# Attention caches loaded as whole key rows, and tile 0's one-hot groups placed earlier and closer

### What does this kernel compute?

```python
ka_all = jnp.concatenate([ca_k, ak], axis=1)   # cache (8, 128, 8, 64) per branch, keys and values
...
oa = lax.map(lambda a: _dsa_one(...), (aq, ka_all, va_all, iq, ika_all, iw))
ob = lax.map(lambda a: _band_one(a[0], a[1], a[2], pos, kpos_b, rel_bias), (bq, kb_all, vb_all))
merged = ga * (oa @ w_br_a) + gb * (ob @ w_br_b)
x = x + merged @ w_out
# _peer: top-16 of the sums of two top-16 lists, per head
ue = u[e]
ve = v[e]
a = jax.nn.gelu(jnp.einsum('nhkd,nd->nhk', ue, hx))
y = jnp.einsum('nhk,nhkd->nd', g * a, ve)
```

### What does the change do?

Each cache tensor is loaded in four pieces of two streams with all 512 columns of a key, into one buffer of 4096 columns that all four tensors use in turn. Keys of a pair are transposed from there; the place of the transposed keys moves to columns 0 to 2047. In the sample tile branch B's scores, softmax and values come somewhat later. Tile 0's one-hot groups begin at place 42.5 and come 2.3 to a place.

```diff
@@ -106,8 +106,8 @@
                  heads_b=11.5, score_b=[12], soft_b=13.5, values_b=[16, 16.5, 16.5, 17],
                  gates=[10, 12, 13.5, 14.5], gate_copy=[10.5, 12.5, 14, 15], branch=[17.5, 18.5], merge=20, out=[20.5, 22], scale=24, h2=24.5)
 SAMPLE_AT = dict(index_heads=5.5, heads_a=12, index=16.5, select=21, score_a=[21.5, 22.5, 23.5, 24], soft_a=26,
-                 values_a=[27.5, 28, 28.5, 29.5], heads_b=26.5, score_b=[29.5, 31, 32.5, 33.5], soft_b=36.5,
-                 values_b=[39, 39.5, 40.5, 41], gates=[34, 35, 38, 41], gate_copy=[37.5, 37.5, 38.5, 41.5],
+                 values_a=[27.5, 28, 28.5, 29.5], heads_b=26.5, score_b=[31.5, 32.5, 33.5, 34.5], soft_b=37,
+                 values_b=[39.5, 40, 40.5, 41], gates=[34, 35, 38.5, 41], gate_copy=[38, 38, 39, 41.5],
                  branch=[44.5, 46.5], merge=48, out=[49.5, 51.5], scale=53.5, h2=55)
 AT = dict(first=FIRST_AT, second=SECOND_AT, sample=SAMPLE_AT)
 
@@ -133,7 +133,7 @@
 SOFT_ENDS = [24, 48]
 
 
-DENSE = [(35, 44, 1.8), (64, 64.5, 4)]
+DENSE = [(35, 42.5, 2.3), (64, 64.5, 4)]
 
 
 ORDER = [[28, 29, 30, 31] + list(range(4, 8)) + list(range(12, 20)) + list(range(4)) + list(range(8, 12)) + [20, 21, 27] + list(range(22, 27)),
@@ -235,14 +235,13 @@
         rbias = part(0, HEADS * 257).rearrange("p (h k) -> p h k", h=HEADS)
         gates_first = part(0, 2048)
         tmp_late = part(0, 2048)
-        raw = part(0, 2048).rearrange("p (s b c) -> p s b c", s=2, b=STREAMS)
         kT = [chunks(part(2048 + 1024 * n, 1024), PAIRS) for n in range(2)]
-        kcT = part(2048, 2048).rearrange("p (s b c) -> p s b c", s=2, b=STREAMS)
+        kcT = part(0, 2048).rearrange("p (s b c) -> p s b c", s=2, b=STREAMS)
         hT_first = chunks(part(4096, 1024), DC)
         v_first = [part(5120 + 512 * n, 512) for n in range(2)]
         cikT = part(4096, 1024).rearrange("p (b c) -> p b c", b=STREAMS)
 
-        vc = part(4096, 2048).rearrange("p (s b c) -> p s b c", s=2, b=STREAMS)
+        cached = part(2048, 4096).rearrange("p (b c) -> p b c", b=STREAMS)
         hT_second = chunks(part(6144, 1024), DC)
         h2T_first = chunks(part(7168, 1024), DC)
         QM = 9 * P
@@ -510,21 +509,18 @@
                         sp.dma_start(bias[:, kind, 4 * odd:4 * odd + 4, :], src).then_inc(S("bias_in"), 16)
                 load_bias(new_bias[:, :, :], NEW, 255, "new_bias_in")
 
-            def cache_load(what, n):
-
-                br, hp = divmod(n, PAIRS)
-                src = i[f"cache_{'ab'[br]}_{what}"][0].rearrange("b k h d -> k b (h d)")[:, :, hp * P:hp * P + P]
-                if n >= 2:
-
-                    b2, hp2 = divmod(n - 2, PAIRS)
-                    if what == "k":
-                        sp.wait_ge(to(C, "transposed"), batch(C, "cache", b2, hp2, 1) + 1)
-                    elif n < 6:
-                        sp.wait_ge(to(C, "pv_done"), b2 * PAIRS + hp2 + 1)
+            def cache_load(n, pairs=range(PAIRS)):
+
+                src = i["cache_" + ("a_k", "a_v", "b_k", "b_v")[n]][0].rearrange("b k h d -> k b (h d)")
+                for m in pairs:
+                    if n == 0:
+                        sp.wait_ge(*[(to(B, "logits_done"), 2), (to(B, "logits_done"), 2), (to(C, "index_done"), 1),
+                                     (to(B, "pv_done"), 2 * PAIRS)][m])
+                    elif n == 2:
+                        sp.wait_ge(to(C, "pv_done"), PAIRS)
                     else:
-                        sp.wait_ge(to(C, "transposed"), batch(C, "cache", 1, hp, 1) + 1)
-                dst = raw if what == "k" or n >= 6 else vc
-                sp.dma_start(dst[:, n % 2], src).then_inc(S(f"{what}cache_in{n % 2}"), 16)
+                        sp.wait_ge(to(C, "transposed"), batch(C, "cache", n // 2, PAIRS - 1, 1) + 1)
+                    sp.dma_start(cached[:, 2 * m:2 * m + 2, :], src[:, 2 * m:2 * m + 2, :]).then_inc(S("cache_in"), 16)
 
             for name in ("bq", "bk"):
                 weights("first", name)
@@ -554,40 +550,25 @@
 
             for name in ("gate2", "gate3", "br_a"):
                 weights("second", name)
-            sp.wait_ge(to(GL, "heads_ready"), 4)
-            cache_load("k", 0)
-            cache_load("k", 1)
+            cache_load(0, [0, 1])
             weights("second", "br_b")
 
             sp.wait_ge(to(B, "logits_read"), 2)
             load_bias(bias[:, 1], P, 127, "sample_bias_in")
-            for name in ("out0", "out1"):
-                weights("second", name)
-
-            sp.wait_ge(to(B, "pv_done"), 2 * PAIRS)
-            sp.wait_ge(to(C, "index_done"), 1)
-            cache_load("v", 0)
-            cache_load("v", 1)
-            cache_load("k", 2)
-            cache_load("k", 3)
+            cache_load(0, [3])
+            weights("second", "out0")
+            weights("second", "out1")
+            cache_load(0, [2])
             weights("second", "pq0")
             weights("second", "pq1")
-            cache_load("k", 4)
-            cache_load("k", 5)
+            cache_load(1)
             weights("second", "pq2")
-            cache_load("v", 2)
-            cache_load("v", 3)
             weights("second", "pq3")
-            cache_load("v", 4)
-            cache_load("v", 5)
-            cache_load("k", 6)
-            weights("sample", "gate0")
-            cache_load("k", 7)
-            for name in ("gate1", "gate2", "gate3"):
+            cache_load(2)
+            for name in ("gate0", "gate1", "gate2"):
                 weights("sample", name)
-                if name == "gate1":
-                    cache_load("v", 6)
-                    cache_load("v", 7)
+            cache_load(3)
+            weights("sample", "gate3")
 
             weights("sample", "br_a")
             sp.wait_ge(to(C, "gate_done"), 4)
@@ -829,7 +810,7 @@
                             yield at["score_" + ab][hp]
                             n = br * PAIRS + hp
                             if n == 0:
-                                act.wait_ge(to(B, "logits_done"), 2)
+                                act.wait_ge(to(GL, "heads_ready"), 4)
                             for half in range(2):
 
                                 waits = [("sample_pair_scored", n - 1)] if n >= 2 else []
@@ -957,11 +938,9 @@
                         act.wait_ge(to(B, "score_done"), 4)
                         act.wait_ge(S("state_stored"), 16 * 15)
                     elif t == 0 and first == 4 * TOKENS:
-                        act.wait_ge(to(C, "pair_scored"), 2 * PAIRS)
+                        act.wait_ge(to(C, "pv_done"), 2 * PAIRS)
                     elif t == 0 and first == 12 * TOKENS:
                         act.wait_ge(to(C, "logits_read"), 2)
-                    elif t == 0 and first == 0:
-                        act.wait_ge(to(C, "pv_done"), 2 * PAIRS)
                     elif t == 0 and first == 22 * TOKENS:
                         act.wait_ge(to(C, "merged_ready"), 1)
                     elif t and g == 0:
@@ -1143,9 +1122,9 @@
                     n = br * PAIRS + hp
                     if L is C:
                         yield AT["sample"]["score_" + "ab"[br]][hp]
-                        pe.wait_ge(S(f"kcache_in{n % 2}"), 16 * (n // 2 + 1))
+                        pe.wait_ge(S("cache_in"), 64 * (2 * br + 1))
                         for half in range(2):
-                            transposes(C, ("cache", br, hp, half), [raw[:, n % 2, b]
+                            transposes(C, ("cache", br, hp, half), [cached[:, b, hp * P:hp * P + P]
                                                                     for b in range(4 * half, 4 * half + 4)])
                         pe.wait_ge(to(C, "transposes_copied"), batch(C, "cache", br, hp, 1) + 1)
                         pe.wait_ge(S("qm_ready"), n + 1)
@@ -1184,9 +1163,8 @@
                                                         for j in range(nk)])
                     pe.wait_ge(to(L, "transposes_copied"), batch(L, "prob", br, hp) + 1)
                     n = br * PAIRS + hp
-                    cached = vc if n < 6 else raw
                     if L is C:
-                        pe.wait_ge(S(f"vcache_in{n % 2}"), 16 * (n // 2 + 1))
+                        pe.wait_ge(S("cache_in"), 64 * (2 * br + 2))
                     for odd in range(2):
                         out = bank[HD * odd:HD * odd + HD, hp * P:hp * P + P]
                         vcols = slice(hp * P + HD * odd, hp * P + HD * odd + HD)
@@ -1203,7 +1181,8 @@
                         for odd in range(2):
                             out = bank[HD * odd:HD * odd + HD, hp * P + b * NEW:hp * P + b * NEW + NEW]
                             p0 = odd * 2 * P + b * NEW
-                            ins = pe.matmul(out, cached[:, n % 2, b, HD * odd:HD * odd + HD], probT[:, hp % 2, p0:p0 + NEW],
+                            ins = pe.matmul(out, cached[:, b, hp * P + HD * odd:hp * P + HD * odd + HD],
+                                            probT[:, hp % 2, p0:p0 + NEW],
```

### Where does the old version spend its time?

The page is one execution under the profiler, slowest core; times in us unless marked ns, Lnnn a source line. Parts: engine busy times, 40 slices in busy tenths (PEclk is TensorE's granted clock), DMA queues, the critical chain, the costliest instruction groups (busy, mean ns, idle before and its releaser), DMA issues.

```text
span 1309.3 us, 12979 instructions
## 1 busy us (share of the span) xinstructions
PE 1086.3 (83%) x4321; PEld 725.8 (55%) x4321; DVE 952.7 (73%) x2063; ACT 318.5 (24%) x844; POOL 665.7 (51%) x570
## 2 busy tenths in 40 slices
PE   6899999897768668564787737799999999999997
PEld 3344673443334567332456736666666666666665
DVE  3621288987699798996887999988966566666666
ACT  1332123232411212031556539920000000000000
POOL 2200058357465665566687565567644554444442
PEclk9999998998979879686887977789999999999999
DMA  9986589859999999999999987789999999999998
GB/s 334 359 304 228 208 307 363 335 204 381 354 372 340 393 331 382 375 382 349 369 375 328 367 314 248 231 309 405 401 410 410 409 410 409 410 409 409 409 409 332
DMA packets 167348, 460.63 MB, mean 352 GB/s; under 512 B 14913, under 2 KB 36849, under 8 KB 167025
## 3 DMA queue, kind: packets, MB, share of 16 engines
q0 software_dynamic: 74784, 271.66, 54.7%
q1 hardware_dynamic: 92496, 188.14, 38.8%
HBM read 453.41 MB, written 6.34 MB: 351 GB/s over the span
## 4 chain that ended last, share of the span: by engine, by line
DMA 39%; PE 25%; DVE 17%; ACT 8%; POOL 4%; SPq 4%; issue 3%; DVEq 0%; ACTq 0%; POOLq 0%
DMA rows_ring<-in_peer_v,expert 16%; DMA rows_ring<-in_peer_u,expert 13%; DVE rows_ring L1748 7%; PE accumA L1062 5%; POOL rows_ring L711 4%; PE accumB L1062 3%; DMA ring<-in_w_in 3%; ACT hot L997 3%; DVE x L1753 2%; PE accumB L1083 2%; PE wide L1310 2%; DMA arena<-in_cache_b_k 2%; PE wide L1222 2%; DMA arena<-in_w_out 2%; ACT arena L744 2%
## 5 line engine op out<-in xcount | busy, mean ns | idle before, releaser
L711 POOL DMA_INDIRECT rows_ring<-in_peer_u,expert x384 | 497.3, 1295 | 335.6 <-DVE dots L1748 240.6
L1748 DVE CUSTOM_DVE_ANT_0 rows_ring<-rows_ring,arena 128x1024 f32<-128x1024 f32 x384 | 459.6, 1224 | 119.3 <-DMA rows_ring<-in_peer_u,expert 116.5
L1362 PE MATMUL wide<-ring,arena 128*128 128x512 f32 x1024 | 441.9, 594 | 0.7 <-issue 0.7
L1362 PEld LDWEIGHTS wide<-ring,arena 128*128 128x128 f32 x1024 | 302.4, 296 | 139.8 <-issue 4.0
L1753 DVE SCALAR_TENSOR_TENSOR x<-rows_ring,dots,x 128x1024 f32<-128x1024 f32 x128 | 164.4, 1285 | 94.3 <-DMA rows_ring<-in_peer_v,expert 93.7
L711 POOL DMA_INDIRECT rows_ring<-in_peer_v,expert x128 | 125.7, 982 | 136.9 <-DVE x L1753 126.5
L1034 PE MATMUL transB<-ident,arena 128*128 128x128 f32 x165 | 31.1, 315 | 45.5 <-ACT arena L744 17.0
L744 ACT ACTIVATE arena<-transB 128x512 f32<-128x512 f32 (+2 forms) x44 | 24.7, 564 | 126.6 <-PE transB L1034 126.6
L1034 PEld LDWEIGHTS transB<-ident,arena 128*128 128x128 f32 x165 | 21.2, 159 | 53.7 <-ACT arena L744 19.6
L1347 PE MATMUL accumA<-arena,hot 128*128 128x128 f32 x128 | 23.0, 337 | 28.6 <-ACT arena L1000 18.4
L1062 PE MATMUL accumA<-ring,arena 128*128 128x512 f32 (+1 forms) x96 | 41.7, 593 | 5.2 <-DMA ring<-in_w_in 3.2
(11 more groups left out here) (297 smaller groups left out, 1410.1 us busy)
## 6 DMA issues: line engine op xcount, KB each, us to landing
ring<-in_peer_v SPq DMA_DIRECT2D x128, 512.0 KB, 6.8
arena<-in_w_in SPq DMA_DIRECT2D x15, 2048.0 KB, 15.7
ring<-in_w_in SPq DMA_DIRECT2D x9, 2048.0 KB
arena<-in_w_pq SPq DMA_DIRECT2D x7, 2048.0 KB, 17.4
ring<-in_w_pq SPq DMA_DIRECT2D x5, 2048.0 KB
arena<-in_w_out SPq DMA_DIRECT2D x4, 2048.0 KB, 14.3
arena<-in_w_br_a SPq DMA_DIRECT2D x3, 2048.0 KB, 13.2
ring<-in_w_br_b SPq DMA_DIRECT2D x3, 2048.0 KB
```

The lines of the kernel that those rows point to most:

```text
L711: pool.indirect_dma_start(rowbuf[:, n % ROWS, :], None, u_rows if n < U_ROWS else v_rows, index).then_inc(S(f"rows{n % ROWS}"), 16)
L1362: return pe.matmul(wide[:, 2 * t + half, :], dense[t][:, :, b], vblock[:, b % VBLOCKS, half * 512:half * 512 + 512], start=b == 0, stop=b ...
L1748: v.tensor_tensor_reduce(row, row, h2[:, t, :], 1.0, 0.0, ALU.mult, ALU.add, dots[:, t, k:k + 1]).then_inc(S("row_used"), 1)
```

### How fast was the old version?

| what | us |
|---|---|
| median of 3 runs | 1313.95 |
| profiled execution, its own time | 1311.09 |
| its span | 1309.3 |
| TensorE busy | 1086.3 (83%) |
| VectorE busy | 952.7 (73%) |
| GpSimd busy | 665.7 (51%) |
| ScalarE busy | 318.5 (24%) |
| data moved | 460.63 MB, mean 352 GB/s |

### What did the forecast say?

DMA engines were taken to bound 340 to 740 us, DVE close behind. Gains of 7, 2 and 2 us made 11, plus 3 for a high before-median: 1300 us, 8 times in 10 between 1285 and 1314.

### Did it help?

Slower: a run takes 1.2% more time than it did.

The changed kernel takes 1321.09 us (median of 4 runs, 1317.89 to 1330.99), the kernel before 1310.2 us beside it (median of 4). One of the four executions of the kernel before took 2206.62 us; it counts in that median but not in the ratio, which rests on the other three (1306.39, 1306.46 and 1313.95 us). The ratio is 1.012, 95% interval [1.0072, 1.0167]: the change makes the kernel slower by about 1.2%, within the 2% band. The profiled execution took 1318.02 us, its span is 1316.2 us (1309.3 before).

The account below looks back on a forecast made before the run.

Parts of the forecast that it names:

- shorter DMA time: About 340 to 740 us: 16,384 cache packets of 512 B become 4,096 of 2 KB, saving 17 to 6 us, 7 counted.
- a load hidden behind later places: Branch B's cached keys, 28.94 us of the chain in one load: later score places should hide 2 MB, about 2 us.
- the one-hot groups: Tile 0's groups end near place 56, not 61: some seven DVE compares leave the DVE-bound stretch, 3 us, 2 after ACT.
- A further 3 us: Allowance in the whole kernel's time: 3 us for a before-median at the upper end of its near pair of runs.
- The way to the other side: Two 2 MB loads of some 18 us exposed in TensorE's order, DVE and rows stalled: near 1335 us; over 2% slower 0.06.

### Why was the prediction wrong?

The forecast was a gain of 11 us from three terms (7 from shorter DMA time, 2 from a load hidden behind later places, 2 from the one-hot groups). None of it showed, and the changed kernel came out 1.2% slower, ratio 1.012 [1.0072, 1.0167]. A further 3 us were set aside for a median of the kernel before that stood high (1313.95 us then, 1310.2 after one more execution); that was right.

The main cause is a stall of VectorE: it waits 8.31 and 4.86 us, 13.2 in all, for TensorE to score the first two head pairs of the sample's branch B, and VectorE is also the engine that consumes the expert rows. It has two makers. The larger is the load of branch B's cached keys, which in the one shared buffer can only be issued when branch A's values are used up. The other is the move of the score places behind most of the last query products. With the keys loaded early (and branch A's values taken with wrong cached rows) the ratio to the kernel before fell from 1.012 to 1.003 [1.0, 1.0061]; with the score places back where they were as well it was 1.0007 [0.9984, 1.003], and the wait was 0.4 us.

- **The load of branch B's keys.** This is the step that cost most. The chain of waits before lay 28.94 us in one such load, and the forecast counted a gain of 2 us for hiding it behind later places. That link cost VectorE nothing in the old trace: the two pairs that it next needed were scored earlier, and the late load was for the fourth pair, which only the softmax three places on waits for (1.23 us). After the change the load in question is that of the first pair. It is issued at 496.6 us, lands at 513.9, and VectorE has stood since 513.7 for a pair that is scored at 521.9.
- **The later places.** They were counted as pure shelter. They also moved the first pair behind query products that it had stood ahead of, and the second behind the last of them and two ScalarE table loads of 1.28 us. With these places alone in the old kernel VectorE waited 3.98 and 5.25 us, and the kernel was 0.36% slower (ratio 1.0036 [1.001, 1.0062]). TensorE does not run level with VectorE there: in the changed kernel it was at branch A's last values, place 29.5, at 495.5 us, when VectorE had begun expert row 124, place 31 (four rows are one place). A place says where in an engine's own order a piece stands, not when it runs. The page "PSUM — Partial Sum Buffer" of the Trainium skill, section "Engine vs sequencer instructions", says that the queues of VectorE, ScalarE and GpSimd are strictly first in, first out; the trace agrees, in that full row buffers lay behind an 8.31 us wait.
- **What bounds the stage.** The forecast said that the DMA engines bound 340 to 740 us, with VectorE close behind, and counted 7 of 11 us of saved DMA time as gain at the end. The saving itself came: queue 1's share times the span fell from 508.0 us (38.8% of 1309.3) to 498.8 us (37.9% of 1316.2), 9.2 us, within the forecast 6 to 17. The gain did not. The kernel with branch B's keys loaded early and the score places back has all the long packets and only 0.4 us of the stall, and its ratio of 1.0007 [0.9984, 1.003] allows a gain of some 2 us where the three terms together promised 11. Nor did the rows ahead of the stall get faster: rows 88 to 128 took 94.3 us before and 96.0 after, 3.10 of them a new wait for a pair of branch A, and 92.7 us with three quarters of the small packets put back. What set the pace of the rows in that stretch, if not the DMA time, no run isolates; VectorE was busy for 78.6 of the 94.3 us. The page "DMA: Bandwidth & Descriptors" of the Trainium skill, section "Specifications", puts the least transfer for line rate at 512 B, by which nothing was to be had in the packets. The trace differs on that: packet by packet, queue 1 of the kernel before took 29.5 ns on average for 512 B and 89.2 ns for 2 KB, so four small packets cost about a third more than one large.
- **The one-hot groups.** Seven compares of 0.69 us are 4.8 us; the forecast counted 3 for moving them out of the stretch that VectorE bounds, and 2 after what ScalarE might take back. With the groups moved alone in the old kernel the ratio was 0.9988 [0.9959, 1.0018]: no loss, and a gain of that size neither shown nor excluded. In the changed kernel their first compare waited 7.53 us for ScalarE, which stood behind a late gate product of TensorE; nothing in the forecast has that wait. It was 6.07 us in the kernel that measured 1.0007 as well, so it is not the 1.2%.
- **The way to the other side.** It was named with its mechanism, a whole-tensor load exposed in TensorE's order with VectorE and the rows behind it, but given two loads and some 1335 us. One load was exposed, and only in part; branch A's keys held TensorE another 2.23 us. The forecast had the right mechanism as its rival and the wrong one in its sum.

Still open: the stall and the time do not go in proportion. Waits of 8.9 and 9.2 us came with ratios of 1.003 and 1.0036, 13.2 us with 1.012, and 19.2 us with 1.0141. The stage after the stall gives part of it back, and not the same part in each kernel: with the places alone, row 136 is 5.8 us late and row 168 only 0.9; in the changed kernel it is 12.2 and 8.9. Between rows 168 and 192, where the wait of 7.53 us lies, the changed kernel falls 1.3 us further behind and the one with the places alone catches up 1.8, so that wait may be a part of the difference. Moving the scores 1.5 places further took all of the stall away and still measured 1.0038 [1.001, 1.0065]; its wait of 3.23 us at the softmax may be a part of that, which no run separates.

### What carries over to other kernels?

When one engine both paces a stream and waits for another engine's results in the same order, look up that wait's margin before moving anything: what is placed between, and when the slower engine really gets there. One large shared buffer makes fewer and larger transfers but ties each load to the last use of the one before, and the time from that use to the next need has to cover the whole load. DMA engines that look full are not proof that DMA time saved will shorten the kernel; compare the pace of the stream, row by row, with and without it, and take out the waits that the change itself adds. A piece that does no harm when moved alone can still wait for another that moved with it, so look at its first instruction in the full change too.

### What did the runs show of the hardware?

Loads with long rows were issued faster, but the length of the rows is not all that counts. SyncE took 1.90 us to issue four loads of 512 KB in 2 KB packets (branch B's keys) and 10.54 us for the same four in 512 B packets; for branch B's values it was 6.88 and 18.63 us. With the keys issued right behind a 2 MB weight load, four loads in 2 KB packets took 11.78 us as well. As SyncE issued in order, slow issue held back what stood behind it: the weight load after branch B's values was issued at 557.85 us with long rows and at 567.62 with short ones, although both kernels began on the values between 547 and 549 us.

A 512 B packet of queue 1 took 29.5 ns of one DMA engine on average and a 2 KB packet 89.2 ns (kernel before, all packets of these sizes), so four small ones cost 29 ns more than one large. From the queue's total the difference is about 36 ns: 9.2 us x 16 engines over 4,096 rows of 2 KB.
